# Side steps ahead of the weight splits in both mixers, convolution steps and late sums rescheduled

### What is the reference?

```python
h = rms_norm(x, norm_mix) * (1.0 + sc1) + sh1          # sc1, sh1, g1, ... = silu(c) @ w_ada + b_ada
z = h @ w_in                                           # 2048 x 6144
q, fz, i, g, glu = split_cols(z, [1024, 1024, 1024, 1024, 2048])
k, log_f = gates of fz
o, s_new = gated_linear_recurrence(q, k, i, log_f, s_hgrn)
o = rms_norm(o, hgrn_norm) * silu(g)                   # per head of 128
ga, gb = split_cols(glu, [1024, 1024])
cv = conv_depthwise(concat(s_conv, ga * sigmoid(gb)), conv_w)      # 31 taps, 1024 channels
cv = silu(layer_norm(cv + conv_b, ln_g, ln_b))
x = x + g1 * (concat(o, cv) @ w_out)
x = x + g2 * (square(relu(h2 @ w_up)) @ w_down)        # h2: norm of the new x
```

### What was edited?

In both mixers ScalarE and VectorE take their side step of a unit ahead of the unit's high and low part, where they took it behind; in layer 1 ScalarE also empties the accumulators ahead of the high part of the last unit. The table of convolution steps has other rates; both tables end in unit 101. The layer norm's sums of the convolution stand two and three units later. The last four mixed tiles of `o` are split two by two, with a count of the semaphore for each. In the output projection ScalarE's gains follow one step later, and the last square stands ahead of its high part. In layer 0 the first adaLN rows are taken one unit earlier.

```diff
--- before.py
+++ after.py
@@ -119,8 +119,9 @@
 def conv_table():
 
 
-    rates = {n: 5 for n in range(11, 24)} | {18: 3, 20: 3} | {n: 2 for n in range(24, 66)} | {n: 4 for n in range(40, 46)} \
-        | {n: 3 for n in range(66, 96)} | {n: 5 for n in range(71, 80)} | {n: 4 for n in range(96, 112)}
+    rates = {n: 5 for n in range(11, 18)} | {n: 3 for n in range(18, 24)} | {n: 1 for n in range(24, 38)} \
+        | {38: 4, 39: 4} | {n: 6 for n in range(40, 46)} | {n: 2 for n in range(46, 71)} | {n: 6 for n in range(71, 79)} \
+        | {n: 3 for n in range(79, 96)} | {n: 4 for n in range(96, 112)}
     table, done = {}, 0
     for n, rate in rates.items():
         there = 2 * TILE_OPS * sum(n > at for at in CONV_IN)
@@ -1202,11 +1203,14 @@
 
 
                 def ready(u, kk):
-                    if n == 0 or u < 2:
+                    if n == 0:
                         if kk == 0:
-                            pe.wait_ge(mix_ready, 4 * n + u + 1)
+                            pe.wait_ge(mix_ready, u + 1)
+                    elif u == 0:
+                        if kk == 0:
+                            pe.wait_ge(mix_ready, 5)
                     elif kk % 2 == 0:
-                        pe.wait_ge(mix_ready, 2 * u + 3 + kk // 2)
+                        pe.wait_ge(mix_ready, 2 * u + 4 + kk // 2)
                 return ready
 
             pe.wait_ge(pool_taken, 4)
@@ -1331,11 +1335,11 @@
                             pe.wait_ge(evacuated, g + 2 * j - 9 + i)
                     pe.wait_ge(lo_ready, NU * (g + j) + u + 1)
                     unit(u, 2 * v + u % 2, j % 2, i, h_hi, h_lo, mix_wait(1), (2 * v, 2 * v + 1))
-                    if n == CONV_END:
+                    if n == CONV_END + 2:
                         pe.wait_ge(conv_step, 1 + 8 * TILE_OPS)
                         pe.wait_ge(cv_done, 4)
                         ln_sums(3, (6, 7), 40).then_inc(ln_psum, 1)
-                    if n == CONV_END + 2:
+                    if n == CONV_END + 5:
                         pe.wait_ge(ors_ready, 8)
                         for b in range(2):
                             pe.wait_ge(ln_sq, b + 1)
@@ -1610,10 +1614,13 @@
                 yield
 
             mixer = mixer0()
-            for i in range(3, 16):
+            for u in range(NU):
+                hi(4, u, 0)
+                next(mixer, None)
+            for i in range(4, 16):
                 for u in range(NU):
+                    next(mixer, None)
                     hi(i + 1, u, 1 - i % 2)
-                    next(mixer, None)
             act.wait_ge(evacuated, 16)
             nc.scalar.activation(z[:, 22:24, :], z[:, 22:24, :], ACT.Silu).then_inc(silu_ready, 1)
             act.preload_act_table_set("natural_log_exp_and_others")
@@ -1758,21 +1765,25 @@
                 act.wait_ge(split_used, NU * (N1 + 23) + 1)
                 nc.scalar.activation(h_hi[:, 0:4, :], z[:, 16:20, :], ACT.Copy).then_inc(mix_hi, 1)
                 yield
+                act.wait_ge(split_used, NU * (N1 + 23) + 2)
+                nc.scalar.activation(h_hi[:, 4:6, :], z[:, 20:22, :], ACT.Copy).then_inc(mix_hi, 1)
+                yield
 
             mixer, norms = mixer1(), norms1()
             for i, c in enumerate(ORDER1):
                 for u in range(NU):
-                    hi(N1 + i + 1, u, 1 - i % 2)
+                    next(mixer, None)
                     if u == NU - 1:
                         act.wait_ge(split_used, NU * (N1 + i) + NU)
                         nc.scalar.activation(z[:, 2 * c:2 * c + 2, :], bank2(i % 2), ACT.Copy).then_inc(evacuated, 1)
+                    hi(N1 + i + 1, u, 1 - i % 2)
                     next(norms, None)
-                    next(mixer, None)
+            next(norms, None)
             act.wait_ge(evacuated, N1 + 24)
             nc.scalar.activation(z[:, 30:32, :], z[:, 30:32, :], ACT.Silu).then_inc(silu_ready, 1)
+            act.wait_ge(mix_f32, 4)
+            nc.scalar.activation(h_hi[:, 6:8, :], z[:, 22:24, :], ACT.Copy).then_inc(mix_hi, 1)
             act.preload_act_table_set("natural_log_exp_and_others")
-            act.wait_ge(mix_f32, 4)
-            nc.scalar.activation(h_hi[:, 4:8, :], z[:, 20:24, :], ACT.Copy).then_inc(mix_hi, 1)
 
             def norm_tail():
 
@@ -1813,18 +1824,22 @@
             for j in range(4):
                 for u in range(NU):
                     hi(g4 + j + 1, u, (j + 1) % 2)
-                    if CONV_END < N1_UNITS + NU * j + u:
+                    if CONV_END + 1 < N1_UNITS + NU * j + u:
                         next(tail_norm, None)
             for _ in tail_norm:
                 pass
+            act.wait_ge(amod_ready, 3)
             for j in range(4, 8):
                 for u in range(NU):
+                    i = 2 * (j - 4) + u // 2
+                    if i == 7 and u % 2:
+                        square(3)(i, i % 2)
                     hi(g4 + j + 1, u, (j + 1) % 2)
-                    if u % 2:
-                        i = 2 * (j - 4) + u // 2
+                    if u % 2 and i < 7:
                         square(3)(i, i % 2)
-                        act.wait_ge(amod_ready, 3)
-                        with_gains(i)
+                    if u % 2 == 0 and i:
+                        with_gains(i - 1)
+            with_gains(7)
             rms(3)
             modulate(3, 1, SH2)
             mlp_layer(1, 4, None)
@@ -2296,13 +2311,16 @@
             for u in range(NU):
                 evac_quarter(3, u)
                 lo(4, u, 0)
+                if u == NU - 1:
+                    ada_rows(0)
                 next(mixer, None)
             for i in range(4, 16):
                 p = i % 2
                 first, second = (2 * i - 8, 2 * i - 7) if i < 8 else (None, i)
-                if first is not None:
+                if first:
                     ada_rows(first)
                 for u in range(NU):
+                    next(mixer, None)
                     lo(i + 1, u, 1 - p)
                     if u == 0 and first is not None:
                         ada_add(first, ada_cols(first))
@@ -2470,17 +2487,18 @@
                     for _ in range(CONV_AT.get(n, 0)):
                         next(taps, None)
                     yield
+                mix_low(5, [(4, 20)], 2)
                 dve.wait_ge(silu_ready, 4)
                 nc.vector.tensor_tensor(z[:, 22:24, :], z[:, 22:24, :], z[:, 30:32, :], ALU.mult).then_inc(mix_f32, 1)
                 dve.wait_ge(mix_f32, 4)
-                mix_low(5, [(4, 20)])
+                mix_low(6, [(6, 22)], 2)
 
             taps = conv()
             mixer, norms = mixer1(), norms1()
             for i in range(24):
                 for u in range(NU):
+                    next(mixer, None)
                     lo(N1 + i + 1, u, 1 - i % 2)
-                    next(mixer, None)
                     next(norms, None)
             next(norms, None)
 
@@ -2503,7 +2521,7 @@
                     nc.vector.tensor_tensor(cvz, cvz, rstd[:, :].unsqueeze(1).broadcast_to([P, 2, T]), ALU.mult).then_inc(ln_done, 1)
                 yield
                 for i in range(4):
-                    mix_low(6 + i, [(8 + 2 * i, 40 + 2 * i)], 2)
+                    mix_low(7 + i, [(8 + 2 * i, 40 + 2 * i)], 2)
                     if i % 2:
                         yield
 
@@ -2548,7 +2566,7 @@
                             nc.vector.memset(sqa[:, m, :], 0.0).then_inc(sq_added, 1)
                     for _ in range(CONV_AT.get(n, 0)):
                         next(taps)
-                    if n > CONV_END:
+                    if n > CONV_END + 1:
                         next(tail_norm, None)
             for _ in tail_norm:
                 pass
```

### Where does the old version spend its time?

The page is one execution under the profiler, slowest core; times in us unless marked ns, Lnnn a source line. Parts: engine busy times, 40 slices in busy tenths (PEclk is TensorE's granted clock), DMA queues, the critical chain, the costliest instruction groups (busy, mean ns, idle before and its releaser), DMA issues.

```text
span 2700.0 us, 54005 instructions
## 1 busy us (share of the span) xinstructions
PE 2600.2 (96%) x22084; PEld 2439.4 (90%) x22084; DVE 1564.6 (58%) x2435; ACT 996.7 (37%) x1118; POOL 138.0 (5%) x178
## 2 busy tenths in 40 slices
PE   7899989899999999999999999989899999999998
PEld 3689879899999999999998999988899999999998
DVE  4465554555455445545557878985664565555654
ACT  2233243422222232223344555445533333333333
POOL 1000151100000000000020010010000000000000
PEclk9899999999999999999999999999999999999999
DMA  9898989799999999999754454554455555555653
GB/s 356 329 302 264 301 256 300 253 294 292 291 301 292 291 292 298 294 290 297 220 185 156 137 163 159 170 170 136 142 185 172 184 173 183 174 183 175 181 177 110
DMA packets 569500, 616.15 MB, mean 228 GB/s; under 512 B 10431, under 2 KB 543133, under 8 KB 568833
## 3 DMA queue, kind: packets, MB, share of 16 engines
q1 hardware_dynamic: 562674, 591.70, 68.9%
q0 software_dynamic: 6720, 22.96, 2.7%
HBM read 602.77 MB, written 13.26 MB: 228 GB/s over the span
## 4 chain that ended last, share of the span: by engine, by line
PE 85%; DVE 6%; DMA 4%; ACT 3%; issue 1%; DVEq 0%; POOL 0%; SPq 0%; ACTq 0%; POOLq 0%
PE ps L808 24%; PE ps L809 24%; PE ps L810 24%; PE pm L861 5%; DMA wide<-in_w_ada 2%; DVE w_lo L1851 2%; ACT w_hi L1384 2%; PE pm L1044 1%; PE pm L896 1%; PE pm L882 1%; DVE h_lo L2028 1%; DVE xa L2023 0%; DVE z L2376 0%; PE pm L1123 0%; DVE acc L2376 0%
## 5 line engine op out<-in xcount | busy, mean ns | idle before, releaser
L1851 DVE TENSOR_TENSOR w_lo<-raw,w_hi 128x1024 fp32r<-128x1024 f32 x720 | 889.3, 1236 | 973.6 <-ACT w_hi L1384 972.7
L1384 ACT ACTIVATE w_hi<-raw 128x1024 fp32r<-128x1024 f32 x720 | 761.7, 1060 | 1443.2 <-PE ps L810 1432.5
L808 PE MATMUL ps<-h_hi,w_hi 128*128 128x264 f32 x3712 | 1083.8, 292 | 14.0 <-DVE h_lo L2028 9.1
L809 PE MATMUL ps<-h_lo,w_hi 128*128 128x264 f32 x3712 | 1064.3, 287 | 0.0
L810 PE MATMUL ps<-h_hi,w_lo 128*128 128x264 f32 x3712 | 1061.6, 286 | 0.0
L808 PEld LDWEIGHTS ps<-h_hi,w_hi 128*128 128x128 f32 x3712 | 706.4, 190 | 44.7 <-issue 40.4
L809 PEld LDWEIGHTS ps<-h_lo,w_hi 128*128 128x128 f32 x3712 | 704.6, 190 | 0.8
L810 PEld LDWEIGHTS ps<-h_hi,w_lo 128*128 128x128 f32 x3712 | 704.4, 190 | 0.0
L808 PE MATMUL ps<-f_hi,w_hi 128*128 128x264 f32 x2048 | 587.8, 287 | 0.0
L809 PE MATMUL ps<-f_lo,w_hi 128*128 128x264 f32 x2048 | 584.6, 285 | 0.0
L810 PE MATMUL ps<-f_hi,w_lo 128*128 128x264 f32 x2048 | 583.2, 285 | 0.0
(11 more groups left out here) (328 smaller groups left out, 1578.9 us busy)
## 6 DMA issues: line engine op xcount, KB each, us to landing
araw<-in_w_ada SPq DMA_DIRECT2D x152, 1024.0 KB, 9.4
raw<-in_mlp_w_up SPq DMA_DIRECT2D x128, 1024.0 KB, 5.7
raw<-in_mlp_w_down SPq DMA_DIRECT2D x128, 1024.0 KB, 5.4
raw<-in_od_w_in SPq DMA_DIRECT2D x48, 1024.0 KB, 5.2
wide<-in_w_ada SPq DMA_DIRECT2D x32, 1024.0 KB, 10.6
raw<-in_ev_w_in SPq DMA_DIRECT2D x32, 1024.0 KB, 6.9
raw<-in_ev_w_out SPq DMA_DIRECT2D x16, 1024.0 KB, 5.9
raw<-in_od_w_out SPq DMA_DIRECT2D x16, 1024.0 KB, 5.4
```

The costliest lines, as they stand in the source:

```text
L808: nc.tensor.matmul(acc, w_hi[:, slot, cols], xh[:, k, :], start=(k == UK * ends[0]), stop=False)
L809: nc.tensor.matmul(acc, w_hi[:, slot, cols], xl[:, k, :], start=False, stop=False)
L1384: nc.scalar.activation(w_hi[:, u, :], raw[:, p, u, :], ACT.Copy).then_inc(hi_ready, 1)
L1851: nc.vector.tensor_tensor(w_lo[:, p, u, :], raw[:, p, u, :], w_hi[:, u, :].bitcast(F32), ALU.subtract).then_inc(lo_ready, 1)
```

### How fast was the old version?

| what | value |
|---|---|
| time, median of 3 runs (lowest to highest) | 2703.33 us (2701.07 to 2707.87) |
| time of the profiled execution | 2701.81 us |
| span of its profile | 2700.0 us |
| TensorE busy | 2600.2 us (96%) |
| VectorE busy | 1564.6 us (58%) |
| ScalarE busy | 996.7 us (37%) |
| VectorE busy in 1700 to 1750 us, in layer 1's mixer | 46.28 of 50 us |
| low part of a unit on VectorE (L1851), mean | 1236 ns |
| a convolution step on VectorE (L2376), mean | 460 ns |

### What did the forecast say?

TensorE, busy 96% of the mixers' span, was taken as the limit. Waits of 17.7 us in layer 1 and 2.5 in layer 0 plus 4 of clock made 24, less 6: 2703.3 - 18 = 2685 us, range 2671 to 2699.

### Faster or slower?

About level: a run takes 0.26% less time than it did.

| | before | after |
|---|---|---|
| time, median (lowest to highest) | 2704.37 us (2699.36 to 2707.87, 9 runs) | 2696.03 us (2691.14 to 2702.98, 9 runs) |
| time of the profiled execution | 2701.81 us | 2702.98 us |
| its span | 2700.0 us | 2701.2 us |

The ratio is 0.9974 with a 95% interval of 0.9962 to 0.9986: 8.3 us less by the medians (2704.37 - 2696.03). The profiled execution of after is the slowest of its nine, so the two spans are alike; what the traces show is where the two programs differ, stage by stage. A loss read from this one execution of after can be larger than the loss by the medians.

The account below looks back on a forecast made before the run.

Parts of the forecast that it names:

- within 0.3%: Outcome for the whole kernel's time: a change of no more than 0.3% either way, chance 0.14.
- layer 0 as a gain of 2.5 us: Layer 0's mixer: of 5.4 us TensorE waited for adaLN rows, the first of two waits goes, 2.5 us.
- The strongest way to the other side: Waiting side steps delay high or low parts, so next products come late: 0.5 us in half of 160 units, 2719 us.
- The layer norm's sums two and three units later: Layer 1's mixer: later sums remove waits for the convolution's end (6.0 us) and the squares (2.2 us).
- The table of convolution steps: Layer 1's mixer: lower rates in units 18 to 23 and 24 to 37 let VectorE reach the scores in time, 4.5 us.
- Split tiles: Layer 1's mixer: two tiles apiece leave 1 of the 4.0 us wait for mixed tiles 4 to 7.
- State updates no longer behind a low part: Layer 1's mixer: perhaps 2 of the 2.9 us wait for sample states go.
- The reserve of 6 us for new waits: 6 us taken off for waits appearing elsewhere: eight units of six steps in a row hold VectorE 4.0 us each.
- The clock: Behind two waits the mean granted clock was 0.74 and 0.75; without the waits 5.1 us return, 4 counted.

### Why the forecast of 18 us became 8

The time was forecast at 2685 us, 18 us under before. It became 2696.03, 8.3 us under: the right way and inside the range of 2671 to 2699, but less than half of the amount. A gain of 0.26% is also the outcome "within 0.3%", which had a chance of 0.14, and not the gain of over 0.3% that had 0.80. The main cause is that the change works against itself. In layer 1's mixer it saves about 16 us, most of it by the later layer norm sums (8.8 us of the stage in the traces) and the new table of convolution steps (3.7 us); in layer 0's mixer the new order (side steps ahead of the high and low parts) costs about 12 us, because VectorE's adaLN steps come late behind it. With layer 0's order alone put back the kernel took 2684.14 us, 11.9 less than the changed kernel and 20.2 less than before: 16.1 of it in layer 1's mixer and about 2 behind it, in units 481 to 736, which the forecast did not have. The changes that reach only the output projection and the split of the mixed tiles were in every kernel tried, so no run shows their worth alone.

**The step that failed: layer 0 as a gain of 2.5 us.** The forecast said that of the 5.4 us that TensorE waited for adaLN rows there, the first of two waits would go. It went, but the same waits grew to 10.7 us in 11, plus 4.2 us for the adaLN sums, and TensorE's units 17 to 64, which are that mixer, took 260.6 us instead of 245.0. I had looked at whether side steps get ready earlier, and at whether the high and low parts get late. I had not looked at a third kind of work in the loop: the adaLN rows (copies of 0.42 us) and adaLN sums (two instructions of 0.22 and 0.18 us) on VectorE, which the diff left behind the low part while it put the mixer's step ahead of both. They moved from behind one step to behind two. The group of adaLN products waits for the sums and the turn for the rows at fixed places in TensorE's order, without the three units of room that weights have (a high part may be made from the end of the unit four before its own).

That this place is the cause is shown: with the rows and sums at the head of VectorE's unit and all else as changed, the kernel took 2677.49 us, 18.5 less, and these waits fell from 14.9 to 2.9 us. The first of the two old waits was gone there, as forecast, and units 17 to 24 took 40.6 us instead of 44.8 before; so that term was real, and the displaced adaLN steps hid it. There are two paths to the loss. On VectorE a side step of some 3.6 us stands ahead of the first sums (160.08 to 163.69 us), which gave the wait of 4.1 us. On ScalarE a side step ahead of the high part makes the low part late and so the rows behind it: seven waits of 0.2 to 1.4 us up to 300 us, and more behind. At 236.05 us the high part began 3.92 us after its place was free; for 2.48 of these ScalarE waited in the side step for a result of TensorE. With ScalarE's order alone put back the kernel took 2684.51 us by the median of four runs from 2679.57 to 2689.53; in its trace the wait of 4.0 us for the sums stayed and units 17 to 64 took 248.4 us. So both paths are shown, but the medians are too loose to share the loss out between them. The Trainium skill, PSUM — Partial Sum Buffer, section "Engine vs sequencer instructions", says that the queues of ScalarE and VectorE are strictly first in, first out; the timelines agree: VectorE's copy of 0.42 us, whose products TensorE had ended by 234.0 us, came out at 238.28 us, right behind a low part for which the engine had been idle 5.77 us.

**The strongest way to the other side** in the forecast, priced at 2719 us, was a side step that holds up the high or low part behind it, so that weights come late. Half of its mechanism came true: a side step does hold up the parts behind it. But no weights came late; what was late was the adaLN work chained to the low part. And it was priced for both mixers, where only layer 0 has such work in the loop.

**Layer 1's mixer: right in sum, in part by luck.** The forecast had 17.7 us of waits and 4 of clock less 6 for new waits, that is 15.7. With layer 0's order back that stage took 479.4 us instead of 495.5, so 16.1. But two terms of 5.0 us together did not come, and the 6 us held back, of which little was needed, covered them. Term by term:

- The layer norm's sums two and three units later, forecast 6.0 + 2.2 us: right, with some clock on top. With them back at their old place (and layer 0's order back too) the kernel took 2691.87 us, 7.7 more by the medians and 8.7 by the ratios, and layer 1's mixer took 8.8 us more.
- The table of convolution steps, 4.5 us for the first scores: the wait fell to 0.8 us, and units 377 to 384 took 32.8 us instead of 38.9. With the old table in the kernel with layer 0's order back these units took 38.9 us again, and the whole stage 3.7 us more: 1.2 of the 6.1 us are lost again in units 441 to 448, at a wait for a sample state, and 1.5 more between these two traces lie in units 401 to 408, where two other kernels with the new table took the shorter time as well. The time was 2685.82 us, 1.7 more by the medians and 4.6 by the ratios, with overlapping intervals; so the table's worth in the whole is not shown beyond noise.
- Split tiles, 3 of 4.0 us: wrong, the wait stayed at 4.2 us. I had put it down to tiles 4 to 7 because of its line, but that line is a helper that makes every mixed low part. In the timeline of before it ends with tiles 0 to 3, the 128x1056 part that ran from 1797.76 to 1799.02 us, and TensorE went on at 1799.17:

```profile
1797.76 1.26 DVE L2228 TENSOR_TENSOR h_lo<-z,h_hi 128x1056 fp32r<-128x1056 f32 x1
...
1802.02 1.26 DVE L2228 TENSOR_TENSOR h_lo<-z,h_hi 128x1056 fp32r<-128x1056 f32 x1 [1.22 <-ACT h_hi L1775]
```

  After the change tiles 0 to 3 are still one part, 1812.51 to 1813.76 us, and TensorE went on at 1813.91. The tiles that the diff split, 4 to 7, are the second row's.
- State updates no longer behind a low part, 2 of 2.9 us: wrong, the waits were 2.2 + 1.9 us after, and 1.9 + 1.2 us with layer 0's order back.
- The reserve of 6 us for new waits in layer 1 stood at the wrong place. It was meant for the units in which VectorE takes six convolution steps, and the trace of after shows no wait of TensorE in them. Outside them the new table brought one wait of 1.2 us in layer 1; the large new waits came in layer 0.

With the order of both mixers back and all else kept, the kernel took 2686.01 us, next to 2684.14 with layer 0's order alone back: in layer 1 the new order is worth nothing that stands clear of the noise, and in layer 0 it is a loss unless the adaLN steps go ahead of it.

**The clock.** The forecast gave back 4 us for two stretches at a granted clock of 0.74 and 0.75, one behind the wait for the first scores and one behind the wait for mixed tiles. The first came back: 1520 to 1530 us has 1.00 after. The second did not fully, as its wait stayed: behind it, at 1810 to 1820 us, the clock was 0.83 after.

```profile
1520.00:1530.00 10.00, 10.00 (x84) 10.00 (x85) 10.00 (x19) 2.41 (x3) 0.00 (x0) 1.00 0.41 126
...
1810.00:1820.00 10.00, 6.09 (x37) 6.12 (x38) 6.92 (x13) 6.36 (x8) 0.00 (x0) 0.83 0.36 110
```

What the forecast left out is a third stretch, at the wait for the end of the convolution: the twenty microseconds from 1820 had a granted clock of 0.83 and 12.12 us of TensorE busy before, and 1.00 and 20.00 after.

### What carries over to other kernels?

When a loop body holds three kinds of work and a change swaps two of them, ask of the third what it now stands behind, and who waits for it at a fixed place; here a copy of 0.42 us and two sums of 0.2 us each behind the wrong neighbours cost 11.9 of the 20.2 us that the rest of the change gained. A wait put down to a helper's line is not yet a cause: find the instance that ended it, by its shape and end in the timeline, before splitting or moving one of the others. A large reordering and small placements of a few steps belong in separate trials, as the small ones gave nearly all of this gain: with the order of both mixers put back they alone made 18.3 us (2704.35 - 2686.01).

### What did the runs show of the hardware?

Short stops were followed by a lower clock as well. In the changed kernel TensorE waited 1.36 us at about 215 us and 1.25 us at about 238 us, and the stretches with them had a granted clock of 0.69 and 0.83, so a part at 1.2 GHz; the stretch with a wait of 1.36 us at 193.6 us was at full clock:

```profile
190.00:200.00 10.00, 8.64 (x85) 7.80 (x87) 6.17 (x12) 5.24 (x7) 0.00 (x0) 1.00 0.86 278
215.00:220.00 5.00, 4.56 (x28) 4.56 (x28) 4.64 (x10) 1.39 (x3) 0.00 (x0) 0.69 0.99 315
235.00:245.00 10.00, 8.75 (x61) 8.54 (x60) 5.50 (x9) 3.65 (x5) 0.82 (x2) 0.83 0.52 181
```

In the kernel with the adaLN steps ahead, which has no such waits there, the twenty microseconds from 230 had 1.00 instead of 0.91. So waits of one length did not cost the same here, and a chain of small ones cost more than their sum: TensorE's units 25 to 32, of layer 0's mixer, took 6.1 us longer than before with waits of 1.4 + 1.3 us in them. What sets the two kinds of wait apart is not shown.
